# Gate matrices requested in panel 4, and the merges of the triangular inverse moved behind VectorE's 32-block inverse

### Which function is being tuned?

```python
xn = rmsnorm(x, norm_mix)
xl, gl, q, k, v, z, b_raw, a_raw, u_pool, g_lru, g_dn, g_pool = split_cols(xn @ w_in)
xl, new_lru_buf = causal_dwconv(xl, lru_buf, lru_conv_w, lru_conv_b)
h, h_last = rg_lru(xl, ...)            # r, i = sigmoid(xl @ block-diagonal gate matrices), then a linear scan
o_lru = h * gelu(gl)
qkv = silu(causal_dwconv([q, k, v], dn_buf, dn_conv_w))   # q, k are then l2-normalized per head
a_mat = eye(C) + where(strict, beta * decay * (k @ k.T), 0.0)
sol = triangular_solve(a_mat, [beta * v, beta * eg * k])  # the gated delta rule of 8 heads, then a scan over chunks
merged = sigmoid(g_lru) * (o_lru @ w_br_lru) + sigmoid(g_dn) * (o_dn @ w_br_dn) + sigmoid(g_pool) * (o_pool @ w_br_pool)
x = x + merged @ w_out
x = x + square(relu(rmsnorm(x, norm_mlp) @ w_up)) @ w_down
```

### Which lines change?

ScalarE requests the gate matrices behind panel 4 and its stores rather than behind the pool branch's copies. VectorE evacuates V's second group (`conv_in(5)`) and does the first V SiLU after 12 columns of the elimination instead of 24; behind the 32-block inverse it does `negate_v` first, and the 64-merge, the second V SiLU and the second `v_cols` ahead of the masking of QKD; `conv_in(6)` comes ahead of `merge_full`. TensorE's merges and V's first two transposes are placed later among the tiles. No arithmetic is added or left out.

```diff
--- before.py
+++ after.py
@@ -581,6 +581,8 @@
             act.dma_start(A["u_out"][:, 512:], TA[64 + HALO + OWN - PB:64 + NH, :]).then_inc(u_stored, 16)
             act.wait_ge(pool_loaded, 16)
             act.dma_start(A["pool_rest"], PST[DT:PB, :]).then_inc(u_stored, 16)
+            for r in (slice(0, 64), slice(64, P)):
+                act.dma_start(v3(GWT[r, :], 2 * KW), v3(A["gates"][r, :], 2 * KW)[:, :, r]).then_inc(gwt_loaded, 16)
             act.activation(GG[:], GL[:], ACT.Square).then_inc(gsq, 1)
 
             panel(5, ZS, ACT.Copy, RT40)
@@ -642,9 +644,6 @@
             act.wait_ge(aux_psum, 15)
             act.activation(groups(DD[:]), panel_by_channel(1, NT), ACT.Copy).then_inc(aux_free, 1)
             root(7, TF[0:104, 4:8], TF[0:104, 0:4])
-            act.wait_ge(aux_psum, 16)
-            for r in (slice(0, 64), slice(64, P)):
-                act.dma_start(v3(GWT[r, :], 2 * KW), v3(A["gates"][r, :], 2 * KW)[:, :, r]).then_inc(gwt_loaded, 16)
             gate_panel(9, 5)
             act.wait_ge(od_psum, 1)
             act.activation(groups(OD[:]), panel_by_channel(0, NT), ACT.Copy).then_inc(od_ready, 1)
@@ -1063,26 +1062,27 @@
             triangle(6)
             triangle(7)
             diagonals()
-            eliminate(0, 24)
+            eliminate(0, 12)
             conv_in(5)
             v_silu(0)
-            eliminate(24, BL - 1)
+            eliminate(12, BL - 1)
             blocks_32()
+            negate_v(1)
             v_cols(0, 3)
             sample_triangles()
             eliminate_sample()
-            negate_v(1)
+            merge_64()
+            v_silu(1)
+            v_cols(1, 4)
             qk = v3(QKD[:], HEADS)
             tt(qk, qk, MASKI[:, None, P - OWN:P].to_broadcast([P, HEADS, OWN]), ALU.mult).then_inc(lot_done, 1)
             qs = v3(QKDS[0:104, 0:2 * DT], 2)
             link(tt(qs, qs, MASK8[0:104, None, :].to_broadcast([104, 2, DT]), ALU.mult))
             link(tt(QG[:], QN[:], EGO[:], ALU.mult))
             dve.sem_inc(qg_ready, 1)
-            merge_64()
             merge_vb()
-            v_silu(1)
+            conv_in(6)
             merge_full()
-            v_cols(1, 4)
             dve.wait_ge(gsq, 1)
             dve.wait_ge(aux_free, 3)
             link(ts(GG[:], GG[:], 0.044715, ALU.mult, 1.0, ALU.add))
@@ -1090,7 +1090,6 @@
             for j in range(4):
                 kd_cols(j, 5 + j)
 
-            conv_in(6)
             dve.wait_ge(gth, 1)
             link(stt(GL[:], GG[:], 1.0, GL[:], ALU.add, ALU.mult))
             dve.wait_ge(t_evac[1], 3)
@@ -1685,13 +1684,13 @@
             in_part(4, 6, 8)
             in_part(5, 0, 3)
             prefix_half(5, 1)
-            in_part(5, 3, 8, {5: lambda: v_t(0, 3)})
-            prefix_half(6, 0, {3: merge_v})
-            in_part(6, 0, 5, {0: merge_d, 1: merge_v2, 3: lambda: v_t(1, 4), 4: merge_d2})
-            prefix_half(6, 1, {1: lambda: kd_t(0, 5), 5: lambda: kd_t(1, 6)})
-            in_part(6, 5, 8, {5: lambda: kd_t(2, 7), 6: lambda: kd_t(3, 8)})
-            in_part(7, 0, 2)
-            prefix_half(7, 0)
+            in_part(5, 3, 8)
+            prefix_half(6, 0)
+            in_part(6, 0, 5, {1: merge_v, 2: lambda: v_t(0, 3), 4: merge_d})
+            prefix_half(6, 1, {5: lambda: v_t(1, 4), 7: merge_v2})
+            in_part(6, 5, 8, {6: merge_d2, 7: lambda: kd_t(0, 5)})
+            in_part(7, 0, 2, {1: lambda: kd_t(1, 6)})
+            prefix_half(7, 0, {1: lambda: kd_t(2, 7), 5: lambda: kd_t(3, 8)})
             in_part(7, 2, 8, {2: lambda: v_t(2, 9), 4: lambda: kds_t(10)})
             prefix_half(7, 1)
             in_part(8, 0, 8, {3: lambda: v_t(3, 11), 4: lambda: vs_t(12), 5: lambda: dn_step(0),
```

### What does the profiler show before the change?

One profiled execution on the slowest core, in us unless ns is written; L12 is line 12 of the kernel. 1 busy time (PEld: TensorE's weight loads), 2 busy tenths in 40 slices (PEclk: granted clock), 3 DMA queues, 4 the chain that ended last, 5 costly groups with the idle time before them and its releaser, 6 DMA issues.

```text
span 933.5 us, 8607 instructions; the slowest of 8 cores (927.4 to 933.5 us)
## 1 busy us (share of the span) xinstructions
PE 729.9 (78%) x3568; PEld 313.8 (34%) x3568; DVE 261.9 (28%) x579; ACT 94.2 (10%) x144; POOL 121.3 (13%) x180
## 2 busy tenths in 40 slices
PE   5999999994999999459979966666666566666664
PEld 4546555642554447336622211111111111111110
DVE  4777545699531221006461110000000000000003
ACT  2222122000000121003240000000000000000000
POOL 1413431303031000306620000000000000000000
PEclk9999999997899998769999999999999999999999
DMA  8999999998579999946699999999999999999995
GB/s 272 328 341 341 337 340 339 336 336 288 198 260 337 344 339 312 339 147 210 207 324 339 344 328 345 345 347 323 349 343 342 330 347 345 329 340 347 345 329 185
DMA packets 44667, 293.49 MB, mean 314 GB/s; under 512 B 7217, under 2 KB 8000, under 8 KB 9556
## 3 DMA queue, kind: packets, MB, share of 16 engines
q1 hardware_dynamic: 39861, 287.61, 91.0%
q10 hardware_dynamic: 4767, 5.33, 1.9%
HBM read 291.22 MB, written 1.70 MB: 314 GB/s over the span
## 4 chain that ended last, share of the span: by engine, by line
DMA 49%; PE 36%; DVE 9%; another core or an unknown queue 3%; POOL 1%; ACT 1%; issue 1%; SPq 0%; POOLq 0%; ACTq 0%; DVEq 0%
DMA b<-in_w 49%; PE main L1292 30%; PE aux L1292 5%; DVE b L711 5%; DVE b L1018 1%; PE aux L1358 1%; POOL b L445 0%; POOL b L444 0%; DVE b L725 0%; DVE b L718 0%; DVE b L714 0%; SPq L334 0%; DVE b L869 0%; DVE b L1008 0%
## 5 line engine op out<-in xcount | busy, mean ns | idle before, releaser
L1292 PE MATMUL main<-b,b 128*40 128x512 f32 (+2 forms) x2752 | 661.6, 552 | 153.6 <-DMA b<-in_w 149.1
L1292 PEld LDWEIGHTS main<-b,b 128*40 128x40 f32 (+2 forms) x2752 | 260.0, 141 | 509.9 <-issue 261.2
L711 DVE TENSOR_TENSOR b<-b 104x512 f32<-104x512 f32 (+8 forms) x37 | 22.2, 599 | 323.3 <-ACT b L686 321.9
L1292 PE MATMUL aux<-b,b 32*32 32x32 f32 (+15 forms) x670 | 60.1, 282 | 31.9 <-DMA b<-in_gates 23.6
L711 DVE TENSOR_TENSOR b<-b,b 128x528 f32<-128x528 f32 (+31 forms) x134 | 73.8, 551 | 15.8 <-DMA b<-in_x 8.2
L1292 PEld LDWEIGHTS aux<-b,b 128*128 128x128 f32 (+10 forms) x670 | 40.4, 135 | 67.6 <-issue 28.1
L442 POOL TENSOR_TENSOR b<-b,b 128x534 f32<-128x534 f32 x11 | 12.0, 1090 | 303.8 <-DVE b L711 261.5
L445 POOL TENSOR_TENSOR b<-b,b 128x534 f32<-128x534 f32 x33 | 47.0, 1425 | 2.6
L444 POOL TENSOR_TENSOR b<-b,b 128x534 f32<-128x534 f32 x33 | 37.3, 1131 | 2.6
L711 DVE TENSOR_TENSOR b<-main,b 128x512 f32<-128x512 f32 (+1 forms) x24 | 9.2, 426 | 90.0 <-PE main L1292 90.0
L718 DVE SCALAR_TENSOR_TENSOR b<-b,b 128x534 f32<-128x534 f32 (+8 forms) x36 | 23.1, 664 | 19.6 <-ACT b L500 10.0
(11 more groups left out here) (122 smaller groups left out, 208.1 us busy)
## 6 DMA issues: line engine op xcount, KB each, us to landing
b<-in_w SPq DMA_DIRECT2D x272, 1024.0 KB, 26.7
b<-in_x SPq DMA_DIRECT2D x1, 1056.0 KB, 13.0
b<-in_pool_w ACTq DMA_DIRECT2D x1, 1024.0 KB, 12.0
b<-in_x SPq DMA_DIRECT2D x2, 264.0 KB, 6.5
b<-in_x SPq DMA_DIRECT2D x1, 528.0 KB, 10.5
b<-in_s_in ACTq DMA_DIRECT2D x1, 512.0 KB, 9.9
out_p_out<-b ACTq DMA_DIRECT2D x2, 256.0 KB, 10.7
out_s_out<-b ACTq DMA_DIRECT2D x2, 256.0 KB, 12.8
```

The lines of the kernel that those rows point to most:

```text
L711: return dve.tensor_tensor(out, a, b, op)
L1292: return pe.matmul(out, a, b, start=start, stop=stop)
```

### How long did it take before?

| | |
|---|---|
| median of 3 runs | 943.21 us (942.27 to 944.13) |
| profiled execution | 935.24 us, of which the trace spans 933.5 us |
| TensorE busy | 729.9 us (78%) |
| VectorE busy | 261.9 us (28%) |
| ScalarE busy | 94.2 us (10%) |
| GpSimd busy | 121.3 us (13%) |
| weight stream's queue | 287.61 MB, 91.0% of 16 DMA engines' span |
| mean DMA rate | 314 GB/s |

### What was predicted before the run?

The weight stream bounds the kernel from 464 to 920 us, after 49.8 us of earlier idle stream. At least 26 + 9 = 35 us and at most 49.8 us go; 42 us taken gives 901 us, range 892 to 915 us.

### Did it help?

The edit saved 4.2% of the run time.

The changed kernel takes 904.39 us against 943.03 us before, a ratio of 0.9578 (95% interval 0.956 to 0.9595). The profiled execution took 902.65 us and its trace spans 900.9 us.

What follows compares the result with a forecast made beforehand.

Steps and rivals of the forecast that it cites:

- TensorE's wait of 23.6 us on the gate matrices: At the gate matrices: requested at 192 us behind panel 4, they land some 100 us before use; the wait goes.
- some 3 us of low clock: Around the gate-matrix wait: granted clock 0.89 over the window, put at 3 us beyond the wait; TensorE some 26 us earlier altogether.
- the latency: Gate-matrix load: its second half needs 53.0 us to land beside the full weight stream.
- The bound: From 464 to 920 us the weight stream limits; before, it idles 19.1 and 30.7 us, 49.8 us together.
- The step that failed: First stage, V's first SiLU: behind 12 columns it is ready near 204 us, so TensorE's 11.8 us wait goes.
- about 9 of the 15.5 us of waits at the inverse: Waits of 11.8 us for the SiLU, 2.7 and about 1 us at two merges; about 9 us won.
- through its tiles by about 223 us and waiting 7 us for the inverse: Before the first merge: tiles done by about 223 us, 32-block inverse near 231 us, TensorE waits 7 us or so.
- bounds of 35 and 49.8 us: Whole gain: at least 26 + 9 = 35 us on TensorE's side, at most 49.8 us on the stream's.
- the 42 us between them: Whole gain: 42 us taken between the two bounds, so 901 us.
- The route to the other side: Merges and V's transposes each wait for VectorE, the recurrent-gate chain becomes the limit: about 947 us; chance of slower 0.02.

### Why was the prediction right, and where a step was not?

**The main cause: the gate matrices are requested 160 us earlier.** The whole change took the kernel from 943.0 to 904.4 us, a ratio of 0.9578, where 901 us was predicted. The prediction said that TensorE's wait of 23.6 us on the gate matrices and some 3 us of low clock would go, 26 us in all, because a request behind panel 4 lands long before use. With that one edit the ratio was 0.9726: 25.6 us less (22 to 29), of the 39.4 us that the whole change is worth on the same chip. With the request put back where it was in the changed kernel, which leaves the reordering alone, TensorE again waited 24.1 us for them and the kernel took 921.78 us, where the whole change at its ratio would take 893.3 us. The weight stream ran on through TensorE's wait (a DMA share of 0.96 from 384 to 407 us) and stood still right behind it (0.03 from 407 to 416 us): by then nothing more could be requested, and SyncE, which requests the weights, waited for up to 35.8 us until TensorE freed a tile.

The 3 us of low clock came out. From the first to the fifth group of matmuls on the gate matrices TensorE needed 23.98 us before (407.35 to 431.33 us) and 20.98 us with the gates requested early (382.87 to 403.85 us). The windows at the start of these stretches, before and with the gates early, have the granted clock at 0.62 behind the wait and at 1.00 without it:

```profile
407.00:416.00 9.00, 8.65 (x28) 4.92 (x28) 0.00 (x0) 0.97 (x2) 0.00 (x0) 0.62 0.03 10
...
382.00:391.00 9.00, 9.00 (x45) 5.55 (x43) 0.30 (x1) 1.45 (x3) 0.00 (x0) 1.00 1.01 340
```

**Why the load takes so long.** The prediction took the latency from the row and did not explain it. In the kernel before, the window from 353 to 407 us, in which the load is in flight, reads as follows (queue, packets, MB, share of 16 engines; q1 is the weights' queue, q10 ScalarE's):

```profile
q1 hardware_dynamic: 2335, 16.93, 93.0%
q10 hardware_dynamic: 2181, 0.70, 5.1%
```

ScalarE's queue, which carries the gate matrices, used 5.1% of the DMA engines' time, 2.8 us out of 54. So the load is not slow by its own work. The queue sent 2181 packets of some 0.3 KB while the weights sent 2335 of some 7 KB: nearly one for one. With the gates requested early and nothing else changed, the same queue was caught beside a full and beside a thinned stream. From 216 to 218 us, and then from 224 to 226 us, when TensorE's wait of 11.8 us had held the weights back:

```profile
q1 hardware_dynamic: 90, 0.65, 90.2%
q10 hardware_dynamic: 91, 0.02, 5.0%
...
q1 hardware_dynamic: 64, 0.47, 74.4%
q10 hardware_dynamic: 387, 0.10, 24.8%
```

With a quarter of the engines' time free, the small packets went four times as fast. The Trainium skill states in "DMA: Bandwidth & Descriptors", section "Queues, rings and completion order", that a DMA engine takes turns between its queues, and sends a whole packet, typically 9 to 17 descriptors, before it switches. The equal counts beside a full stream agree with taking turns; whether a packet of the profile is one of these packets, no run shows. By this reading each small piece of the load waits for a big one of the stream. It rests on the traces alone: no run changed the size of the pieces.

The load needed 68.4 us in the changed kernel, and not the 53.0 us that the prediction counted on. It did no harm, as it landed 111 us before use.

**The bound.** The prediction said that the stream limits the kernel behind 464 us, so that what counts is how much of the stream's idle time ahead of that goes. The runs bear it out to about 5 us, where the interval is narrow enough to tell:

| kernel | idle stream, slowest core, us | less than before | median of eight cores, us | less than before | time less by, us |
|---|---|---|---|---|---|
| before | 18.7 + 31.0 = 49.7 | | 42.6 | | |
| gates early alone | 15.6 + 7.0 = 22.6 | 27.1 | 20.1 | 22.5 | 25.6 (22 to 29) |
| reordering alone | 4.2 + 30.0 = 34.2 | 15.5 | 31.6 | 11.0 | 10.1 (8 to 12) |
| gates early and V evacuated after 12 columns, merges in their old places | 8.3 + 7.0 = 15.3 | 34.4 | 14.9 | 27.7 | 36.5 (25 to 48) |
| whole change, but V evacuated after 24 columns | 4.2 + 6.0 = 10.2 | 39.5 | 8.1 | 34.5 | 39.4 (38 to 41) |
| whole change | 2.1 + 6.0 = 8.1 | 41.6 | 5.1 | 37.5 | 39.8 (38 to 41) |

The idle time is one minus the DMA share over 180 to 284 us and 370 to 470 us. The shares are given to 0.01, so a sum is good to 1 us. Of the kernel before there is one trace, from the first chip, and its cores differ, from 35.7 to 49.7 us; the slowest has the most. So the account gives the order and the size of the gains, and an agreement to 0.1 us, as in the last row but one, is luck.

The trace of the whole change started slowly: the stream ran at 322 GB/s up to 180 us, against 329 before, and TensorE came into the first stage 1.7 us late. A second trace of the same kernel, on another chip, had 329 to 331 GB/s on six of its cores, so the slow start belongs to that execution and not to the change.

**The step that failed: what takes the 11.8 us wait away.** The prediction said that evacuating V after 12 columns of the elimination instead of 24 removes TensorE's wait of 11.8 us for V's first SiLU, and that about 9 of the 15.5 us of waits at the inverse are won. The size is near. V's third transposes, a fixed place in TensorE's list, started at 283.74 us before and at 271.43 us with the reordering alone, 12.3 us earlier (11.9 us by the medians of the eight cores), and the reordering is worth 10 to 14 us of the kernel's time. The credit is wrong. With V evacuated after 24 columns again and all else as in the changed kernel, the ratio was 0.9578, the very ratio of the change, and the same transposes started at 271.42 us. With the evacuation after 12 columns but the merges in their old places the wait of 11.8 us did go, but the transposes came only at 279.15 us: 3.7 us earlier than without the split (2.6 us by the medians), as a wait of 10.5 us at the first merge took its place. In the first trace of the whole change, the one with the slow start, they came at 275.57 us; in the second, its four cores that took less than 896 us had them at 267.1 to 271.9 us.

By these traces the pace is set by VectorE's list of 31 columns, behind which the 32-block inverse is ready between 228 and 233 us in every order, since VectorE hardly ever waits on the way there. TensorE can only be given work that does not need the inverse until then. The late placement of the merges gives it such work: it puts four more blocks of a half-group and two panel tiles ahead of the first merge, and V's first transposes behind it. With that in place, an evacuation at 12 or at 24 columns only decides whether TensorE waits behind those tiles (5.9 us, and 2.0 us for weights, with the reordering alone) or in front of them (6.6 us). No run separates the late placement on TensorE from VectorE's new order behind the inverse. With the old order on both, and the split at 12 columns, TensorE waited only 0.3 to 1.2 us in all behind its first merge, so at the old places there was little for VectorE's order to win; whether the late placement needs it stays open.

**What it sized wrongly.** The prediction had TensorE through its tiles by about 223 us and waiting 7 us for the inverse. With the reordering alone it was so: through at 222.6 us, 5.9 us of wait. In the changed kernel it was through at 229.1 us and waited 3.6 us, because it had first waited 4.8 us for weight tiles: relieved of its own waits, it ran into the stream. The sum, 901 us, missed the measured 904.4 us by 3 us, and that it came so near is in part luck: its terms gave bounds of 35 and 49.8 us, and the 42 us between them was chosen and not worked out. The route to the other side, each merge waiting for VectorE in turn, did not appear: the three later merges started without any wait.

### What carries over to other kernels?

Where a weight stream limits the last long stretch, count in the earlier stretches how long the stream stands still, and weigh each edit by how much of that it removes; TensorE's own waits are the same account only as long as it does not catch up with the stream. Here 0.5 MB of gate matrices, cut into some 2000 pieces, needed 45 to 68 us to land beside a full weight stream and under 3 us of the DMA engines' time. By the traces, such a load has a latency that goes with the number of its pieces; request it as soon as its buffer is free, and not when it is needed. When a wait goes because something was done earlier, look at the next thing that needs the same engine: here that engine, VectorE, was hardly ever idle, and what helped was to give the waiting one, TensorE, other work.

### What did the runs show of the hardware?

While GpSimd worked, VectorE's operations on two SBUF inputs took as long as GpSimd's. The timeline of VectorE in the changed kernel with V's evacuation back at 24 columns, GpSimd's convolution starting right behind the evacuation:

```profile
218.75 2.30 DVE L710 TENSOR_TENSOR b<-b,b 128x112 f32<-128x112 f32 x2
...
221.38 2.20 DVE L710 TENSOR_TENSOR b<-b,b 128x96 f32<-128x96 f32 x2
...
228.04 0.45 DVE L710 TENSOR_TENSOR b<-b,b 128x48 f32<-128x48 f32 x2
```

and in the changed kernel, with the convolution 12 columns earlier:

```profile
207.20 2.40 DVE L710 TENSOR_TENSOR b<-b,b 128x304 f32<-128x304 f32 x2
...
226.69 0.58 DVE L710 TENSOR_TENSOR b<-b,b 128x112 f32<-128x112 f32 x2
```

A pair on 112 elements a row takes 0.58 us alone and 2.30 us beside GpSimd; a pair on 304 beside it takes 2.40 us, hardly more. So each operation costs about 1.1 to 1.2 us there, whatever its size, beside GpSimd's own of 1.1 to 1.4 us, and a run of small operations loses more to the same convolution than one of large ones. The Trainium skill says in "GPSIMD Engine Reference", section "1. Specifications", that GpSimd's SBUF interface is shared with VectorE, with contention for VectorE's operations that have two SBUF inputs; the trace agrees, with 2.30 us against 0.58 us. Moving the convolution among larger operations thus seems to buy VectorE something: on one chip TensorE's first merge started at 228.46 us with the evacuation after 12 columns (the reordering alone), and at 229.74 us with 24 (the gates requested early alone); the medians of the eight cores are 227.7 and 230.0 us. The two kernels differ in more than that, and no run shows this 1 to 2 us in the kernel's time.
